# A feed-forward block with its first product formed transposed, and its RMS scale moved behind the second product

## The chip, the cores and the metric

The kernel runs on one core of a Trainium2 chip. The metric is the device time of one execution in microseconds, the median of several runs. PE is TensorE, DVE is VectorE, ACT is ScalarE, POOL is GpSimd, SP is SyncE, which here only issues transfers.

## What is computed

One layer of a hybrid decoder trunk on x of 256 rows (tokens) by 1024 channels, in float32. The attention and convolution branches and their merge come first; the change lies in the feed-forward block behind them and in the last norm:

```python
x = x + merged @ w_out[l]
h = rmsnorm(x, g_ffn[l])
x = x + jnp.square(jax.nn.relu(h @ w_ff1[l])) @ w_ff2[l]
return rmsnorm(x, g_final)
```

Here rmsnorm(x, g) is x times the inverse root of mean(x*x) + 1e-6 of its row, times g; w_ff1 is 1024 x 4096 and w_ff2 is 4096 x 1024.

## The kernel before

**Products.** Every float32 product is made from three products in the type float32r: each operand is split into a high part (a cast) and a low part (the rest). The function products (L755) issues for one 128-row slice k of the contraction the three matmuls low x high (L759), high x high (L760) and high x low (L763). The stationary operand, loaded by a weight load of its own for every matmul, is a 128 x 128 tile of the activations (a_hi, a_lo, b_hi or b_lo: transposed, channels on partitions, 256 tokens along the row); the moving operand is 512 columns of the weights. The result stands as tokens x columns in one bank of PSUM.

**Weights.** They come in units of 512 channels x 512 columns (1 MB), in four slots. SP loads a unit into raw, ACT casts it to w_hi (L358, in the loop L502), DVE subtracts to w_lo (L528, in the loop L716), PE uses it and counts the semaphore used. A unit is 2 token tiles x 4 slices x 3 = 24 matmuls.

**Feed-forward block.** The 4096 hidden columns are taken in 8 blocks of 512. A block has two units of the first product (b_hi and b_lo with w_ff1, 1024 channels) and two of the second (the hidden block with w_ff2). The sums of the second product stay in banks 0 to 3 for all blocks; four matmuls with zeros (L963) open them. The first product of block 0 stands ahead of the loop (L949). The loop (L965) runs 7 times: in turn i it forms the first product of block i + 1 (j = 0 and 1, banks 6 and 7) and the second product of block i (j = 2 and 3). The second product of the last block follows the loop (L986).

**Hidden values.** ACT applies relu with the inverse RMS of the row as scale (L484, rows of tokens, tile nat); POOL squares them (L340, L344); PE transposes them into banks 4 and 5, eight 128 x 128 transposes (L955, by L746), behind unit j = 0 of the next turn; ACT casts them to a_hi (L491), DVE subtracts to a_lo (L709). The inverse RMS comes from POOL (L327) out of sums of squares that ACT and DVE make (L478, L699).

**The end.** For each token tile and half of the columns DVE adds the second product to the residual (L727) and multiplies by the last gain (L729), ACT sums squares (L514), POOL makes the inverse root, DVE and ACT scale (L740, L518), and SP and ACT store.

**Order.** There is no scheduler: each engine runs its own list in the order written, and semaphores hold it. In the loop the lists of ACT, DVE and PE have one section for each j.

Of the kernel before, what the change touches and what calls it, by code (L numbers as in the profile page):

```python
# [6 lines left out]
P = 128  # L7
T = 256
# [9 lines left out]
W = 512  # L18
# [54 lines left out]
def build(nc, x, g_mix, w_in, b_glu, w_dw, b_dw, ln_g, ln_b, w_conv_pw, b_conv_pw,  # L73
# [28 lines left out]
    with ExitStack() as ctx:  # L102
# [41 lines left out]
        half_neg = sb("half_neg", [P, TT])  # L144
        rstd = sb("rstd", [P, 3 + TT, TT])
# [10 lines left out]
        bias_raw = gfin_bc  # L156
        silu_x = zn[:, :, :].rearrange("p t c -> p (t c)").rearrange("p (c t) -> p c t", c=CC)
# [85 lines left out]
        sq_hidden = sem("sq_hidden")  # L243
        f_tr = sem("f_tr")
# [60 lines left out]
        def _(pool):  # L305
# [43 lines left out]
        def _(act):  # L349
# [71 lines left out]
            for n in range(U_LOOP):  # L421
# [46 lines left out]
                if n in (U_OUT + 3, U_FF):  # L468
                    half = 0 if n == U_OUT + 3 else 1
                    act.wait_ge(h_tr, half + 1)  # L470
                    for c in range(4):
                        k = 4 * half + c
                        nc.scalar.activation(b_hi[:, k], chunks(TB)[:, c], ACT.Copy,
                                             scale=vec[:, V_GFFN + k:V_GFFN + k + 1]).then_inc(h_hi, 1)
# [12 lines left out]
            def hidden_high(blocks):  # L487

                for t in range(TT):
                    act.wait_ge(f_tr, blocks * 2 + (t - 1))  # L490
                    nc.scalar.copy(a_hi[:, 0:4, t * P:t * P + P], tile_chunks(TB, t)).then_inc(f_hi, 1)  # L491

            act.wait_ge(used, U_LOOP)
            act.wait_ge(rstd_made, 3)
            relu_out()
            with act.Fori(0, FB - 1) as i:
                for j in range(4):
# [5 lines left out]
                    if j == 0:  # L503
                        hidden_high(i + 1)
                    if j == 1:
                        act.wait_ge(used, i * 4 + (U_LOOP + 2))
                        act.wait_ge(sq_hidden, i + 1)
                        relu_out()
            hidden_high(FB)
# [512 lines left out]
```

## Time and profile before

| | us |
|---|---|
| median of 3 runs (381.32 to 382.54) | 382.37 |
| the profiled execution | 381.17 |
| span of its trace, first to last instruction | 379.4 |
| PE busy, of the span | 358.9 (95%) |
| DVE busy | 236.5 (62%) |
| ACT busy | 175.6 (46%) |
| POOL busy | 27.4 (7%) |
| mean granted clock of TensorE | 0.993 |

Busy time is the share in which an engine has an instruction under way. Matmuls are pipelined, so their records overlap and are longer than the time from one start to the next; what a matmul costs in a stream is read from the distance of the starts. PE stands for matmuls, PEld for the weight loads beside them. In a timeline "[3.01 <-PE ps L763]" means that the engine was idle for 3.01 us and that the instruction of that line ended it.

### The profile page before, as it was taken

What the parts mean: (1) busy time and instruction counts of PE and PEld (TensorE: products, weight loads), DVE (VectorE), ACT (ScalarE), POOL (GpSimd) and SP (SyncE); (2) the same over time, 40 slices, a digit from 0 to 9 for tenths busy, and PEclk for the clock granted to TensorE, in tenths of its full rate; (3) what the DMA queues carried; (4) which work ended last, traced back from release to release, by engine and by line L of the source; (5) the groups of instructions that cost most, each with busy time, mean ns of one, the idle gap of its engine ahead of it and who ended that gap; (6) DMA issues with size and microseconds to landing.
All of it is one profiled execution on the core that took longest, in us unless ns stands there. A gap on an engine that the chain in (4) does not pass through costs nothing.

```text
span 379.4 us, 4474 instructions
## 1 busy us (share of the span) xinstructions
PE 358.9 (95%) x1699; PEld 293.1 (77%) x1700; DVE 236.5 (62%) x297; ACT 175.6 (46%) x203; POOL 27.4 (7%) x27
## 2 busy tenths in 40 slices
PE   6899999999999768999999999999999999999983
PEld 3688888777788656888887888888888888888872
DVE  1882799698899968994652453716337362453444
ACT  3775455644484415344544623636064371624323
POOL 2000000000040000000021100101010010100100
PEclk9999999999999989999999999999999999999998
DMA  8999275342353433649343472663926448360002
GB/s 297 374 342 325 60 235 156 107 149 93 96 212 116 167 111 111 200 149 316 112 135 140 171 234 101 226 213 111 313 91 233 138 163 279 111 221 0 0 0 111
DMA packets 31864, 63.70 MB, mean 168 GB/s; under 512 B 1098, under 2 KB 1258, under 8 KB 31852
## 3 DMA queue, kind: packets, MB, share of 16 engines
q1 hardware_dynamic: 31548, 63.00, 49.1%
q10 hardware_dynamic: 304, 0.53, 0.4%
q8 instruction: 8, 0.13, 0.1%
q14 instruction: 4, 0.03, 0.0%
HBM read 62.48 MB, written 1.05 MB: 167 GB/s over the span
## 4 chain that ended last, share of the span: by engine, by line
PE 74%; DVE 18%; DMA 3%; issue 2%; ACT 2%; SPq 0%; POOLq 0%; POOL 0%; ACTq 0%; DVEq 0%
PE ps L759 23%; PE ps L760 23%; PE ps L763 23%; DVE conv L565 9%; DVE w_lo L528 5%; PE ps L746 4%; DMA raw<-in_w_in_dram 3%; PE ps L821 1%; DVE smax L571 1%; DVE zn L642 1%; ACT w_hi L358 1%; PE ps L824 0%; DVE o_nat L587 0%; DVE zn L646 0%; DVE smax L573 0%
## 5 line engine op out<-in xcount | busy, mean ns | idle before, releaser
L759 PE MATMUL ps<-w_hi,a_lo 128*128 128x512 f32 x304 | 119.8, 394 | 4.0 <-DVE a_lo L540 2.2
L763 PE MATMUL ps<-w_lo,a_hi 128*128 128x512 f32 x304 | 118.5, 390 | 0.3 <-DVE w_lo L545 0.3
L760 PE MATMUL ps<-w_hi,a_hi 128*128 128x512 f32 x304 | 118.3, 389 | 0.0
L716 DVE TENSOR_TENSOR w_lo<-raw,w_hi 128x2048 fp32r<-128x2048 f32 x28 | 63.6, 2307 | 40.1 <-ACT w_hi L502 40.1
L528 DVE TENSOR_TENSOR w_lo<-raw,w_hi 128x2048 fp32r<-128x2048 f32 x29 | 66.2, 2287 | 6.0 <-ACT w_hi L358 5.9
L759 PEld LDWEIGHTS ps<-w_hi,a_lo 128*128 128x128 f32 x304 | 57.1, 188 | 16.1 <-DVE w_hi L534 2.4
L358 ACT CAST w_hi<-raw 128x2048 fp32r<-128x2048 f32 (+1 forms) x30 | 56.3, 1882 | 25.1 <-PE ps L763 22.2
L763 PEld LDWEIGHTS ps<-w_lo,a_hi 128*128 128x128 f32 x304 | 57.1, 188 | 12.8 <-DVE w_lo L545 0.8
L760 PEld LDWEIGHTS ps<-w_hi,a_hi 128*128 128x128 f32 x304 | 57.1, 188 | 11.3
L759 PE MATMUL ps<-w_hi,b_lo 128*128 128x512 f32 x160 | 63.7, 398 | 0.5 <-ACT nat L484 0.5
L760 PE MATMUL ps<-w_hi,b_hi 128*128 128x512 f32 x160 | 62.6, 391 | 0.0
L763 PE MATMUL ps<-w_lo,b_hi 128*128 128x512 f32 x160 | 62.5, 391 | 0.0
L502 ACT CAST w_hi<-raw 128x2048 fp32r<-128x2048 f32 x28 | 52.8, 1913 | 3.4 <-PE ps L763 3.4
L565 DVE SCALAR_TENSOR_TENSOR conv<-z,dw,conv 128x256 f32<-128x256 f32 x120 | 50.7, 502 | 0.0
L709 DVE TENSOR_TENSOR a_lo<-ps,a_hi 128x512 fp32r<-128x512 f32 x16 | 10.3, 686 | 52.1 <-ACT a_hi L491 52.1
L491 ACT CAST a_hi<-ps 128x512 fp32r<-128x512 f32 x16 | 8.6, 589 | 67.4 <-PE ps L746 67.4
L759 PEld LDWEIGHTS ps<-w_hi,b_lo 128*128 128x128 f32 x160 | 30.3, 189 | 6.9 <-ACT nat L484 1.0
L763 PEld LDWEIGHTS ps<-w_lo,b_hi 128*128 128x128 f32 x160 | 30.2, 189 | 6.4
L760 PEld LDWEIGHTS ps<-w_hi,b_hi 128*128 128x128 f32 x160 | 30.2, 189 | 5.9
L344 POOL TENSOR_TENSOR nat<-nat 128x1024 f32<-128x1024 f32 x7 | 13.3, 1894 | 136.2 <-ACT nat L484 136.2
L484 ACT ACTIVATE nat<-ps,rstd 128x512 f32<-128x512 f32 x16 | 10.1, 686 | 26.9 <-PE ps L763 26.9
L746 PE MATMUL ps<-ident,nat 128*128 128x128 f32 x112 | 14.3, 272 | 0.0
(104 smaller groups left out, 188.4 us busy)
## 6 DMA issues: line engine op xcount, KB each, us to landing
raw<-in_w_ff_dram SPq DMA_DIRECT2D x32, 1024.0 KB, 5.5
raw<-in_w_in_dram SPq DMA_DIRECT2D x17, 1024.0 KB, 5.3
raw<-in_w_out_dram SPq DMA_DIRECT2D x4, 1024.0 KB, 5.1
raw<-in_w_attn_up_dram SPq DMA_DIRECT2D x2, 1024.0 KB, 5.0
raw<-in_w_conv_pw_dram SPq DMA_DIRECT2D x2, 1024.0 KB, 5.6
res<-in_x_dram SPq DMA_DIRECT2D x2, 512.0 KB, 3.7
raw<-in_w_in_dram SPq DMA_DIRECT2D x2, 512.0 KB, 6.7
gfin_bc<-in_g_final_dram SPq DMA_DIRECT2D x1, 512.0 KB, 5.8
```

Source lines behind the costliest of these rows:

```text
L344: nc.gpsimd.tensor_tensor(nat[:, :, W:D], nat[:, :, 0:W], nat[:, :, 0:W], ALU.mult).then_inc(sq_hidden, 1)
L358: nc.scalar.copy(w_hi[:, n % SLOTS, part], raw[:, n % SLOTS, part]).then_inc(hi_made, 1)
L484: last = nc.scalar.activation(nat[:, t, 0:W], ps[:, SB0 + t], ACT.Relu, scale=rstd[:, 2, t:t + 1])
L502: nc.scalar.copy(w_hi[:, slot], raw[:, slot]).then_inc(hi_made, 1)
L528: nc.vector.tensor_tensor(w_lo[:, n % SLOTS], raw[:, n % SLOTS], w_hi[:, n % SLOTS].bitcast(F32), ALU.subtract).then_inc(lo_made, 1)
L565: nc.vector.scalar_tensor_tensor(out=conv[:, c], in0=z[:, c, tap:tap + T], scalar=dw[:, m:m + 1], in1=conv[:, c], op0=ALU.mult, op1=ALU.ad ...
L709: nc.vector.tensor_tensor(a_lo[:, 0:4, tok], tile_chunks(TB, t), a_hi[:, 0:4, tok].bitcast(F32), ALU.subtract).then_inc(f_lo, 1)
L716: nc.vector.tensor_tensor(w_lo[:, slot], raw[:, slot], w_hi[:, slot].bitcast(F32), ALU.subtract).then_inc(lo_made, 1)
L746: return nc.tensor.transpose(dst, src, ident[0:src.shape[0], 0:src.shape[0]])
L759: nc.tensor.matmul(dst, lo[:, tok], w_hi[:, slot, k], start=start, stop=False)
L760: nc.tensor.matmul(dst, hi[:, tok], w_hi[:, slot, k], start=False, stop=False)
L763: return nc.tensor.matmul(dst, hi[:, tok], w_lo[:, slot, k], start=False, stop=stop)
```

## The change

The first product of the feed-forward block changes sides: a new function up takes a 128 x 128 tile of the weights as the stationary operand and 256 columns (all tokens) of b_hi or b_lo as the moving one. Its result is the hidden block with hidden columns on partitions and tokens along the row, in the first 256 columns of banks 4 to 7, one bank for each 128 hidden columns. So a unit of the first product is 4 column groups x 4 slices x 3 = 48 matmuls of 256 columns. The transposes of the hidden values are gone.

Relu has no scale any more; it is taken in two halves of two banks each, the first as soon as two of the four banks are complete (semaphore ff1_half). The square moves from POOL to DVE, and the high and low parts are taken from the square in SBUF. The last block goes to b_hi and b_lo instead of a_hi and a_lo. The row's scale, squared (rsq, a reciprocal of mean square plus epsilon), multiplies the sums of the second product at the end, in the step that adds the residual. The transposes of the residual ahead of the block use banks 0 to 3 instead of 4 and 5.

```diff
@@ POOL
             inverse_root(1, ln_var[:], 2)
-            inverse_root(2, ms[:, 1], 3)
-
-            pool.wait_ge(relu_made, 1)
-            nc.gpsimd.tensor_tensor(nat[:, :, W:D], nat[:, :, 0:W], nat[:, :, 0:W], ALU.mult).then_inc(sq_hidden, 1)
-            with pool.Fori(1, FB) as i:
-                pool.wait_ge(relu_made, i + 1)
-                pool.wait_ge(f_tr, i * 2)
-                nc.gpsimd.tensor_tensor(nat[:, :, W:D], nat[:, :, 0:W], nat[:, :, 0:W], ALU.mult).then_inc(sq_hidden, 1)
@@ ACT
-            def relu_out():
-
-                for t in range(TT):
-                    last = nc.scalar.activation(nat[:, t, 0:W], ps[:, SB0 + t], ACT.Relu, scale=rstd[:, 2, t:t + 1])
-                last.then_inc(relu_made, 1)
...
+            def relu_out(blocks, units):
+
+                for half in range(2):
+                    if half == 0:
+                        act.wait_ge(ff1_half, blocks)
+                    else:
+                        act.wait_ge(used, units)
+                    pair = slice(2 * half, 2 * half + 2)
+                    nc.scalar.activation(hid[:, pair], ps[:, TB + 2 * half:TB + 2 * half + 2, 0:T],
+                                         ACT.Relu).then_inc(relu_made, 1)
+
+            def hidden_high(dst, blocks):
+
+                act.wait_ge(square_made, blocks)
+                nc.scalar.copy(dst[:, 0:4], hid_sq).then_inc(f_hi, 1)
@@ ACT, loop
                     if j == 0:
-                        hidden_high(i + 1)
+                        act.wait_ge(used, i * 4 + U_LOOP)
+                        hidden_high(a_hi, i + 1)
                     if j == 1:
-                        act.wait_ge(used, i * 4 + (U_LOOP + 2))
-                        act.wait_ge(sq_hidden, i + 1)
-                        relu_out()
-            hidden_high(FB)
+                        act.wait_ge(square_made, i + 1)
+                        relu_out(i + 2, i * 4 + (U_LOOP + 2))
+            hidden_high(b_hi, FB)
@@ DVE
+            def hidden_square(blocks):
+
+                dve.wait_ge(relu_made, blocks * 2)
+                dve.wait_ge(f_lo, blocks - 1)
+                nc.vector.tensor_tensor(hid_sq, hid, hid, ALU.mult).then_inc(square_made, 1)
...
                     if j == 0:
-                        hidden_low(i + 1)
-            hidden_low(FB)
+                        hidden_low(a_hi, a_lo, i + 1)
+                    if j == 1:
+                        hidden_square(i + 2)
+            hidden_low(b_hi, b_lo, FB)
+            dve.wait_ge(rsq_made, 1)
@@ DVE, end
-                    nc.vector.tensor_tensor(res[:, t, part], ps[:, 2 * t + col], res[:, t, part], ALU.add).then_inc(y_made, 1)
+                    nc.vector.scalar_tensor_tensor(out=res[:, t, part], in0=ps[:, 2 * t + col], scalar=rsq[:, t:t + 1],
+                                                   in1=res[:, t, part], op0=ALU.mult, op1=ALU.add).then_inc(y_made, 1)
@@ PE
+            def up(slot, j, between=None, place=0):
+
+                for c in range(4):
+                    cols = slice(c * P, c * P + P)
+                    for k in range(HK):
+                        dst, kk = ps[:, TB + c, 0:T], HK * j + k
+                        nc.tensor.matmul(dst, w_hi[:, slot, k, cols], b_lo[:, kk], start=kk == 0, stop=False)
+                        nc.tensor.matmul(dst, w_hi[:, slot, k, cols], b_hi[:, kk], start=False, stop=False)
+                        last = nc.tensor.matmul(dst, w_lo[:, slot, k, cols], b_hi[:, kk], start=False, stop=kk == KD - 1)
+                    if j == 1 and c == 1:
+                        last.then_inc(ff1_half, 1)
...
+                last.then_inc(used, 1)
@@ PE, loop
-                    if j == 0:
-                        pe.wait_ge(relu_made, i + 1)
+                    if j < 2:
+                        if j == 0:
+                            pe.wait_ge(relu_made, i * 2 + 2)
+                        up(j, j)
+                        continue
...
-                    if j == 0:
-                        pe.wait_ge(sq_hidden, i + 1)
-                        hidden_transposed()
-
-            pe.wait_ge(sq_hidden, FB)
-            hidden_transposed()
+
             weights(U_LAST + 1)
+            pe.wait_ge(f_lo, FB)
```

Where instructions move: on PE in the loop, between unit j = 0 and unit j = 1. Before, eight transposes stand there (L746, ident is the identity); names behind "<-" are moving operand, then stationary operand:

```order
L759 MATMUL ps<-w_hi,b_lo 128x512
L760 MATMUL ps<-w_hi,b_hi 128x512
L763 MATMUL ps<-w_lo,b_hi 128x512
L746 MATMUL ps<-ident,nat 128x128 [waits sq_hidden]
L746 MATMUL ps<-ident,nat 128x128 x7
L968 REGISTER_ALU
L759 MATMUL ps<-w_hi,b_lo 128x512 [waits lo_made,hi_made]
```

After, at the same place (the lines have other numbers in the changed kernel):

```order
L965 MATMUL ps<-b_lo,w_hi 128x256
L966 MATMUL ps<-b_hi,w_hi 128x256
L967 MATMUL ps<-b_hi,w_lo 128x256
L985 REGISTER_ALU
L965 MATMUL ps<-b_lo,w_hi 128x256 [waits lo_made,hi_made]
```

The two units follow each other with nothing between them, and the operands have changed sides.

On PE behind the loop, before:

```order
L763 MATMUL ps<-w_lo,a_hi 128x512
L965 REGISTER_ALU
L965 COMPARE_AND_BRANCH
L746 MATMUL ps<-ident,nat 128x128 [waits sq_hidden]
L746 MATMUL ps<-ident,nat 128x128 x7
L759 MATMUL ps<-w_hi,a_lo 128x512 [waits f_lo,lo_made,hi_made]
```

And after:

```order
L773 MATMUL ps<-w_lo,a_hi 128x512
L982 REGISTER_ALU
L982 COMPARE_AND_BRANCH
L769 MATMUL ps<-w_hi,b_lo 128x512 [waits f_lo,lo_made,hi_made]
L770 MATMUL ps<-w_hi,b_hi 128x512
```

The last unit of the second product now stands directly behind the loop; it waits for f_lo as before, which DVE counts when the hidden values are split.

On DVE at the head of the loop, before:

```order
L712 ISA
L716 TENSOR_TENSOR w_lo<-raw,w_hi 128x2048 [waits hi_made]
L708 ISA
L709 TENSOR_TENSOR a_lo<-ps,a_hi 128x4x128 [waits f_hi] x2
L715 REGISTER_ALU
L716 TENSOR_TENSOR w_lo<-raw,w_hi 128x2048 [waits hi_made]
```

And after, with the square (L709 of the changed kernel) behind the second split, where it waits for the relu of the next block:

```order
L722 TENSOR_TENSOR w_lo<-raw,w_hi 128x2048 [waits hi_made]
L713 REGISTER_ALU
L714 TENSOR_TENSOR a_lo<-nat,a_hi 128x1024 [waits f_hi]
L721 REGISTER_ALU
L722 TENSOR_TENSOR w_lo<-raw,w_hi 128x2048 [waits hi_made]
L707 ISA
L709 TENSOR_TENSOR nat<-nat 128x1024 [waits f_lo,relu_made]
L721 REGISTER_ALU
L722 TENSOR_TENSOR w_lo<-raw,w_hi 128x2048 [waits hi_made]
```

The splits of the units for the next turn (j = 2 and 3) stand behind that square in DVE's list.

## Rows read from the trace of the kernel before

**Rows 1.** The page's table of busy time: busy us, share, instructions.

```profile
PE 358.9 (95%) x1699; PEld 293.1 (77%) x1700; DVE 236.5 (62%) x297; ACT 175.6 (46%) x203; POOL 27.4 (7%) x27
```

**Rows 2.** Busy time in one turn: us, PE, PEld, DVE, ACT, POOL, PEclk, DMA, GB/s.

```profile
252.40:275.00 22.60, 22.60 (x105) 18.82 (x104) 10.37 (x6) 9.67 (x8) 1.90 (x1) 1.00 0.57 184
```

**Rows 3.** Timeline of PE in the loop: start us, us, engine, line, operation, tiles.

```profile
209.99 0.39 PE L759 MATMUL ps<-w_hi,b_lo 128*128 128x512 f32 x1
...
221.55 0.39 PE L759 MATMUL ps<-w_hi,a_lo 128*128 128x512 f32 x1
```

**Rows 4.** Timeline of ACT over one turn of the loop.

```profile
275.66 1.07 ACT L491 CAST a_hi<-ps 128x512 fp32r<-128x512 f32 x2 [9.40 <-PE ps L746]
...
281.55 1.27 ACT L484 ACTIVATE nat<-ps,rstd 128x512 f32<-128x512 f32 x2 [3.01 <-PE ps L763]
282.71 3.71 ACT L502 CAST w_hi<-raw 128x2048 fp32r<-128x2048 f32 x2
...
298.31 1.07 ACT L491 CAST a_hi<-ps 128x512 fp32r<-128x512 f32 x2 [9.40 <-PE ps L746]
```

**Rows 5.** Timeline of PE between the loop's units j = 0 and j = 1.

```profile
274.79 0.39 PE L763 MATMUL ps<-w_lo,b_hi 128*128 128x512 f32 x1
275.03 1.03 PE L746 MATMUL ps<-ident,nat 128*128 128x128 f32 x8
275.82 0.48 PE L759 MATMUL ps<-w_hi,b_lo 128*128 128x512 f32 x1
```

**Rows 6.** Timeline of PE ahead of the loop.

```profile
199.72 0.39 PE L763 MATMUL ps<-w_lo,b_hi 128*128 128x512 f32 x1
200.18 0.81 PE L963 MATMUL ps<-zero_b 128*128 128x512 bf16 x3
201.47 0.50 PE L759 MATMUL ps<-w_hi,b_lo 128*128 128x512 f32 x1 [0.48 <-ACT nat L484]
```

**Rows 7.** Timeline of PE behind the loop.

```profile
359.97 0.39 PE L763 MATMUL ps<-w_lo,a_hi 128*128 128x512 f32 x1
...
362.29 0.47 PE L759 MATMUL ps<-w_hi,a_lo 128*128 128x512 f32 x1 [1.06 <-DVE a_lo L709]
362.60 0.39 PE L760 MATMUL ps<-w_hi,a_hi 128*128 128x512 f32 x1
```

**Rows 8.** Timeline of DVE in the turn of rows 4.

```profile
284.65 6.78 DVE L716 TENSOR_TENSOR w_lo<-raw,w_hi 128x2048 fp32r<-128x2048 f32 x3 [3.78 <-ACT w_hi L502]
```

**Rows 9.** Groups by line and shape: busy us, mean ns, idle before.

```profile
L484 ACT ACTIVATE nat<-ps,rstd 128x512 f32<-128x512 f32 x16 | 10.1, 686 | 26.9 <-PE ps L763 26.9
...
L727 DVE TENSOR_TENSOR res<-ps,res 128x512 f32<-128x512 f32 x4 | 2.8, 692 | 4.7 <-PE ps L763 4.7
...
L587 DVE TENSOR_TENSOR o_nat<-ps,rinv 128x128 f32<-128x128 f32 x8 | 1.9, 283 | 0.0
...
L605 DVE SCALAR_TENSOR_TENSOR z<-ps,vec,conv 128x256 f32<-128x256 f32 x4 | 1.7, 483 | 7.4 <-ACT conv L432 7.4
...
L549 DVE TENSOR_TENSOR w_lo<-raw,w_hi 128x1024 fp32r<-128x1024 f32 x1 | 1.2, 1219 | 0.0
...
L358 ACT CAST w_hi<-raw 128x1024 fp32r<-128x1024 f32 x1 | 1.1, 1050 | 0.9 <-DMA raw<-in_w_in_dram 0.9
```

**Rows 10.** Timeline of loads and matmuls in the attention's last product, at 84.7 us.

```profile
84.58 0.30 PEld L851 LDWEIGHTS ps<-v_nat,probs_t 128*128 128x128 f32 x2
...
84.58 0.33 PE L851 MATMUL ps<-v_nat,probs_t 128*128 128x64 f32 x2
```

**Rows 11.** Timeline of weight loads ahead of the loop, beside rows 6.

```profile
199.95 0.55 PEld L963 LDWEIGHTS ps<-zero_b 128*128 128x128 bf16 x4 [0.26 <-issue]
```

**Rows 12.** Busy time and granted clock behind the convolution, columns as in rows 2.

```profile
137.90:138.40 0.50, 0.50 (x3) 0.36 (x2) 0.50 (x2) 0.00 (x0) 0.00 (x0) 0.50 0.00 0
```

**Rows 13.** Timeline of PE in the same stretch.

```profile
137.94 0.63 PE L760 MATMUL ps<-w_hi,b_hi 128*128 128x512 f32 x1
138.37 0.46 PE L763 MATMUL ps<-w_lo,b_hi 128*128 128x512 f32 x1
```

More of the change, by code:

```diff
@@ L144, in build @@
         half_neg = sb("half_neg", [P, TT])
+        rsq = sb("rsq", [P, TT])
         rstd = sb("rstd", [P, 3 + TT, TT])
@@ L242, in build @@
         relu_made = sem("relu_made")
-        sq_hidden = sem("sq_hidden")
-        f_tr = sem("f_tr")
+        ff1_half = sem("ff1_half")
+        square_made = sem("square_made")
+        rsq_made = sem("rsq_made")
         f_hi = sem("f_hi")
@@ L472, in _ @@
                         k = 4 * half + c
-                        nc.scalar.activation(b_hi[:, k], chunks(TB)[:, c], ACT.Copy,
+                        nc.scalar.activation(b_hi[:, k], chunks(2 - 2 * half)[:, c], ACT.Copy,
                                              scale=vec[:, V_GFFN + k:V_GFFN + k + 1]).then_inc(h_hi, 1)
@@ L479, in _ @@
                                              accum_out=sq_sum[:, 1, t:t + 1]).then_inc(sq_made, 1)
-            def relu_out():
-                for t in range(TT):
-                    last = nc.scalar.activation(nat[:, t, 0:W], ps[:, SB0 + t], ACT.Relu, scale=rstd[:, 2, t:t + 1])
-                last.then_inc(relu_made, 1)
[L487 to L494, printed above, removed]
-            relu_out()
+            def relu_out(blocks, units):
[10 more added lines that the diff above has]
+                nc.scalar.copy(dst[:, 0:4], hid_sq).then_inc(f_hi, 1)
+            act.wait_ge(sq_made, 2 * TT)
+            relu_out(1, U_LOOP)
             with act.Fori(0, FB - 1) as i:
@@ L686, in _ @@
                         dve.wait_ge(h_hi, k // 2 * 2 + 2)
-                        nc.vector.scalar_tensor_tensor(out=b_lo[:, k], in0=chunks(TB)[:, c],
+                        nc.vector.scalar_tensor_tensor(out=b_lo[:, k], in0=chunks(2 - 2 * half)[:, c],
                                                        scalar=vec[:, V_GFFN + k:V_GFFN + k + 1],
@@ L699, in _ @@
                     nc.vector.tensor_scalar(ms[:, 1], sq_sum[:, 1, 0:TT], 1.0 / D, EPS, ALU.mult, ALU.add).then_inc(ms_made, 1)
+                    dve.wait_ge(ms_made, 3)
+                    nc.vector.reciprocal(rsq[:], ms[:, 1]).then_inc(rsq_made, 1)
                 if n + AHEAD < U_LOOP + AHEAD_LOOP:
@@ L947, in _ @@
                          place=1 if half == 1 else HK - 1, tiles=True)
+            def up(slot, j, between=None, place=0):
[8 more added lines that the diff above has]
+                        last.then_inc(ff1_half, 1)
+                    if c == place and between is not None:
+                        between()
+                last.then_inc(used, 1)
             for half in range(2):
                 pe.wait_ge(h_lo, 4 * half + 4)
-                unit(U_FF + half, b_hi, b_lo, HK * half, lambda t: SB0 + t, half == 0, half == 1,
-                     (lambda: res_transposed(1)) if half == 0 else None, place=1)
-            def hidden_transposed():
-                for t in range(TT):
-                    for c in range(4):
-                        last = transpose(tile_chunks(TB, t)[:, c], nat[:, t, W + c * P:W + c * P + P])
-                    last.then_inc(f_tr, 1)
+                weights(U_FF + half)
+                up((U_FF + half) % SLOTS, half, (lambda: res_transposed(1)) if half == 0 else None)
             for bank in range(4):
```

31 lines of the change are left out of this document (13 added, 18 removed).

## Prediction

> **What bounds the kernel now.** First comes the page's busy table [rows 1]: PE is busy for 95% of the span, every other engine for far less. That alone does not tell whether PE is packed tightly, since matmul records overlap, so next come the stretches. In one turn of the feed-forward loop [rows 2] PE is busy for the whole 22.60 us at a granted clock of 1.00, the upper of its two levels (2.4 GHz), while DVE works 10.37, ACT 9.67 and POOL 1.90 us. So in the loop only the number of PE steps and the time between their starts count, not the work of the other three engines, as long as they come in time. The DMA engines are busy for 0.57 of it, so the weights arrive in time for a turn that is some per cent shorter.
>
> How fast PE goes is read from starts, not from the records' lengths (0.39 us each, overlapping). In [rows 3] the product that starts at 209.99 and the one that starts at 221.55 are 51 products apart: 11.56 / 51 = 0.2267 us per 512-column product, with its own weight load beside it. The turn itself is 298.31 - 275.66 = 22.65 us [rows 4]. It holds 4 units of 24 products, 96 x 0.2267 = 21.76 us; the other 0.89 us are the eight transposes of the hidden rows, which [rows 5] shows between two products: 274.79 + 0.23 = 275.02 to 275.82, plus the late start of the product behind them.
>
> Outside the loop there are two PE gaps. Ahead of it, PE waits for the two relu steps [rows 6]: the last product starts at 199.72 and ends at 199.95, four zero products fill some 0.9 us, and the first loop product comes at 201.47 with its load of 0.11 still to run, so the products are 201.58 - 199.95 = 1.63 us apart. Behind the loop [rows 7] the last product ends at 359.97 + 0.23 = 360.20 and the next stream begins at 362.60 - 0.23 = 362.37: 2.17 us of transposes, the wait for the split of the hidden values (1.06 us of idle time, ended by DVE's L709) and a fresh load.
>
> **The change, part by part.** *Transposes gone.* The first product is now formed transposed, so nothing is left to transpose: 8 transposes x 0.111 = 0.89 us in each of 7 turns, all on PE, which is the bound: 7 x 0.89 = 6.23 us saved.
>
> *End of the loop.* Relu, square and split of the last block no longer depend on PE's transposes and can run under the two units ahead of the last one. In the old trace two weight casts follow the relu pair on ACT (3.71 us) and DVE splits three slots in 6.78 us, 2.26 each [rows 4, 8]. In the last turn two slots are left to split. Counted from the end of the relu, ACT has the two casts, to 3.7, then the cast of the hidden values, 1.05 [rows 9], to 4.8; DVE has the square of 1.22 (as the split of as many elements [rows 9]), which hides under the first cast, then two splits from 1.9 on, to 6.4, then the hidden split of 1.22, to 7.6 us. PE meanwhile has two units ahead of it, 2 x 5.44 = 10.9 us, of which the relu takes 0.9: 10.0. The hidden values are ready with 2.4 us to spare, so the whole 2.17 us go.
>
> *Start of the loop.* Half of the relu now runs before the last product ends, the other half behind it. The pair takes 1.27 us [rows 4], one takes 0.69 [rows 9]: 0.58 us saved. The four zero products stay and nearly fill what is left.
>
> *Scale moved to the end.* The inverse RMS is no longer waited for ahead of the relu (it was done long before, so nothing is saved). Its square is a reciprocal of two numbers per partition on DVE, off the path. At the end the plain addition (0.69 us, 512 columns) becomes a scaled one. A scaled step of 256 columns takes 0.48, and a plain step grows from 0.283 at 128 to 0.692 at 512 columns, 1.07 ns per column [rows 9]; 0.48 + 256 x 0.00107 = 0.75, so 0.06 us more for the last one, which stands on the path; the earlier ones lie beside products.
>
> *Work on ACT, DVE and POOL.* POOL loses eight squares of 1.9 us, DVE gains eight of 1.22, relu and split get about as long as before in sum; DVE goes from 10.4 to about 11.5 us per turn of 22. DVE's square now waits in its queue for the relu, and behind it stand the splits of the next turn's first two slots. By the same count these end 0.9 + 4.2 = 5.1 and 7.3 us behind the second unit of a turn and are wanted 10.9 and 16.3 us behind it: two units of second product hide them and it costs nothing; without that cover each us late would be paid 7 times.
>
> *The first product itself* is the open term. 16 units of 24 products of 512 columns become 16 units of 48 of 256 columns: 384 x 226.7 ns against 768 x c. No change if c = 113.3 ns; each ns beyond costs 0.77 us. The trace has no such product, so c is bounded by rows. From below: a weight load goes with every product, and loads of this size with a short product (64 columns) between them follow each other every 0.30 - 0.19 = 0.11 us [rows 10] (one load's record is 0.19 long); I take 111 ns as the floor of c. That is also above the 106.7 ns that 256 columns take at 2.4 GHz. From above: 512 columns at 2.4 GHz are 213.3 ns, and 226.7 are seen; if the 13.3 ns are paid by every product whatever its width, c = 106.7 + 13.3 = 120. What are these 13.3 ns? Not the load that runs beside: behind the product of 199.72 no load starts until 199.95 [rows 6, 11], and it took 0.23 all the same. And at the lower level (1.2 GHz, a granted clock of 0.50 [rows 12]), behind the slow transposes of the convolution, two products start 138.37 - 137.94 = 0.43 us apart [rows 13], which is 512 / 1.2 = 426.7 ns with nothing on top. An extra step between products would show there too. So it looks more like a limit on how fast the columns come in at full clock, which grows with the columns: 113.3. I take c = 115, near that end: 768 x 1.7 = 1.3 us lost.
>
> Sum: -6.23 - 2.17 - 0.58 + 0.06 + 1.3 = -7.6 us. The profiled execution took 381.17 us (span 379.4 and 1.8 around it) and would take 373.6; it lies 1.2 us under the median of 382.37, so on the median the forecast is **374.8 us**.
>
> **The rivals.** *A, the extra is paid per product* (c = 120): 5.1 us lost, -8.9 + 5.1 = -3.8, 378.6 us. For it: the 13.3 ns are there in every steady pair. Against it: the row at half clock.
>
> *B, the load is the floor* (c = 111): -8.9 - 1.8 = -10.7, 371.7 us. For it: [rows 10]. Against it: it needs the 13.3 ns to vanish with narrower products. The Trainium skill (TensorE: Matmul & The Clock Gate, section Back-to-back issue gap) gives N/2.4 + 2.5 ns between warm matmuls, 109 ns for 256 columns. By that the sum would be 3.2 us lower than with 113.3, about 370; the trace disagrees with the rule at 512 columns, 226.7 against 216.
>
> *C, slower: reading both operands becomes the bound.* Per product PE now reads 512 moving and 128 stationary columns in 226.7 ns. If one rate is shared by both, 256 + 128 columns take 226.7 x 384 / 640 = 136 ns, and 768 x 22.7 = 17.4 us are lost: +8.5, 390.9 us. It decides from c = 113.3 + 8.9 / 0.768 = 125 ns on. Against it stands the product without a load beneath it, which was no faster. In its extreme the load hides under nothing (111 + 107 ns per product) and the kernel takes over 450 us; but then a 512-column product would take 213 + 111 = 324 ns, not 227 [rows 3]. The Trainium skill (same page, section Why this matters for your kernels) advises keeping all dimensions at 512 or more for efficiency; that advice speaks for C, and no row here tests it.
>
> *D, the new wait bites.* DVE's square waits for the relu and holds up the weight splits; PE then waits for them in each turn. 1.1 us per turn would eat the 7.6. The count above leaves over 5 us of slack, so this is unlikely; it would give about 382.
>
> **How the numbers follow.** Forecast (c from 112 to 118) 0.52, A 0.24, B 0.06, C 0.13 with its extreme, D 0.05. Faster by over 0.3% (1.1 us, about what a measurement of this kernel can tell from no change): forecast, A and B, 0.82. Within 0.3%: D, 0.05. Slower: C, 0.13. The range runs from B with a little off for the spread of the runs (1.2 us), 371.5, past A with as much on top, 380.0; C and D are left out.
>
> **What would show it.** Starts of the 256-column products 0.113 to 0.117 us apart and a turn of 21.8 to 22.0 us say the forecast is right; 0.120 and 22.4 say A; 0.111 says B; 0.136 and 23.9 say C. No PE idle time over 0.1 us in the loop or between its end and the last unit says that the waits are as counted; PE idle time that ends with w_lo says D. If the start gap stays at 1.6 us or the end gap at 2.2 us, that term was wrong.

## The result, and the profile after

| | before | after |
|---|---|---|
| median, us | 382.13 (381.32 to 382.54) | 378.54 (377.72 to 378.95) |
| ratio, 95% interval | | 0.991 [0.989, 0.994] |
| profiled execution, us | 381.17 | 378.52 |
| span of its trace, us | 379.4 | 376.7 |

The median of before is that of four runs here; the forecast was counted from three (382.37 us). The changed kernel is 3.6 us faster, where 7.6 were forecast. That is rival A almost to the number (378.6 us).

The busy table of after, and its groups of products and of the hidden steps (line, engine, operation, tiles | busy us, mean ns of one | idle us before them and what ended them), answer to [rows 1, 9]:

```profile
PE 357.7 (95%) x2019; PEld 307.7 (82%) x2020; DVE 245.9 (65%) x298; ACT 174.7 (46%) x195; POOL 9.6 (3%) x18
...
L965 PE MATMUL ps<-b_lo,w_hi 128*128 128x256 f32 x256 | 72.6, 284 | 0.0
...
L709 DVE TENSOR_TENSOR nat<-nat 128x1024 f32<-128x1024 f32 x7 | 8.6, 1225 | 46.4 <-ACT nat L485 46.4
L485 ACT ACTIVATE nat<-ps 128x512 f32<-128x512 f32 x16 | 9.6, 598 | 60.4 <-PE ps L967 60.4
```

PE is still the bound, and POOL has lost its squares. The long idle times of DVE and ACT there cost nothing as long as PE doesn't wait. The windows of after (busy time in a stretch) show that it doesn't: one turn of the loop, to be held against [rows 2] (columns: us, then busy us and instructions of PE, PEld, DVE, ACT and POOL, granted clock, DMA share, GB/s).

```profile
214.20:236.60 22.40, 22.40 (x146) 20.51 (x145) 11.53 (x6) 9.58 (x7) 0.00 (x0) 1.00 0.59 195
```

PE is busy all through at a granted clock of 1.00. How long a turn takes is read from ACT's timeline, from the second half of one relu to the same step a turn later, as [rows 4] was for before:

```profile
214.41 0.60 ACT L485 ACTIVATE nat<-ps 128x512 f32<-128x512 f32 x1 [2.28 <-PE ps L967]
...
236.83 0.60 ACT L485 ACTIVATE nat<-ps 128x512 f32<-128x512 f32 x1 [2.28 <-PE ps L967]
```

The turn is 236.83 - 214.41 = 22.42 us; the prediction had named 21.8 to 22.0 for the forecast and 22.4 for A. PE's timeline of after says why, and shows the start of the loop as well, the place of [rows 6]:

```profile
201.28 0.28 PE L967 MATMUL ps<-b_hi,w_lo 128*128 128x256 f32 x1
201.40 0.28 PE L965 MATMUL ps<-b_lo,w_hi 128*128 128x256 f32 x1
201.52 0.28 PE L966 MATMUL ps<-b_hi,w_hi 128*128 128x256 f32 x1
201.64 0.28 PE L967 MATMUL ps<-b_hi,w_lo 128*128 128x256 f32 x1
201.99 0.81 PE L980 MATMUL ps<-zero_b 128*128 128x512 bf16 x3
202.61 0.38 PE L965 MATMUL ps<-b_lo,w_hi 128*128 128x256 f32 x1
202.83 0.28 PE L966 MATMUL ps<-b_hi,w_hi 128*128 128x256 f32 x1
202.95 0.28 PE L967 MATMUL ps<-b_hi,w_lo 128*128 128x256 f32 x1
```

The 256-column products start 0.12 us apart (120 ns in 727 of 759 distances of the whole trace). Between the last one ahead of the zero products and the first behind them, 0.95 us are left of the 1.63: the last ends at 201.64 + 0.12 = 201.76, the first loop product starts at 202.83 - 0.12 = 202.71.

The other gap, that of [rows 7], is gone. In PE's timeline of after the first product with the last hidden block (b_lo) follows its predecessor by 359.64 - 359.42 = 0.22 us, and DVE's timeline shows the split for it ended at 355.77 + 1.22 = 356.99, 2.65 us before it is wanted:

```profile
359.42 0.39 PE L773 MATMUL ps<-w_lo,a_hi 128*128 128x512 f32 x1
359.64 0.39 PE L769 MATMUL ps<-w_hi,b_lo 128*128 128x512 f32 x1
```

```profile
355.77 1.22 DVE L714 TENSOR_TENSOR b_lo<-nat,b_hi 128x1024 fp32r<-128x1024 f32 x1
```

The stages of the two profiles add up so: seven turns 7 x (22.42 - 22.65) = -1.61, the end of the loop -2.17, its start -0.68, the 96 narrow products ahead of the loop +0.64 (6.7 ns each), and the tail behind the last product +0.05. That is -3.77 us, and the medians say -3.6.

The two profiled executions differ by only 2.65 us, because one stretch that the change doesn't touch ran differently. Behind PE's wait for the convolution the clock fell in both, and stayed down longer in the profile of after. Windows of the same 11.2 us, of before and then of after:

```profile
130.20:141.40 11.20, 6.11 (x25) 4.97 (x25) 8.19 (x17) 3.05 (x3) 0.70 (x1) 0.85 0.44 160
```

```profile
130.20:141.40 11.20, 6.07 (x19) 5.04 (x19) 8.19 (x17) 3.05 (x3) 0.70 (x1) 0.70 0.43 152
```

The mean granted clock is 0.85 and 0.70, and PE gets 25 matmuls done in one and 19 in the other. In the timelines behind it, the products are 0.43 us apart until 138.4 in before and until 141.1 in after. This is worth some 1.2 us: the twelfth product behind the transposes starts at 140.52 us in before and at 141.72 in after, although after had begun the transposes 0.24 us earlier. Whether it is chance or comes with the change was the second question for the experiments.

### The profile page after: what moved, and what is told of

The parts are those of the page before. It is cut to its first block, busy times and chain, and to the rows that moved or that the text cites. A ratio compares the mean times of both kernels' runs of the same rounds, so it can differ in the third digit from the quotient of the medians.

```text
span 376.7 us, 5090 instructions
## 1 busy us (share of the span) xinstructions
PE 357.7 (95%) x2019; PEld 307.7 (82%) x2020; DVE 245.9 (65%) x298; ACT 174.7 (46%) x195; POOL 9.6 (3%) x18
## 4 chain that ended last, share of the span: by engine, by line
PE 75%; DVE 19%; issue 2%; DMA 2%; ACT 1%; SPq 0%; POOLq 0%; POOL 0%; DVEq 0%
PE ps L769 15%; PE ps L773 15%; PE ps L770 15%; DVE conv L564 9%; PE ps L965 8%; PE ps L966 8%; PE ps L967 8%; DVE w_lo L527 5%; PE ps L756 3%; DMA raw<-in_w_in_dram 2%; PE ps L831 1%; DVE a_lo L539 1%; DVE smax L570 1%; DVE zn L641 1%; PE ps L834 0%
## 5 line engine op out<-in xcount | busy, mean ns | idle before, releaser
L965 PE MATMUL ps<-b_lo,w_hi 128*128 128x256 f32 x256 | 72.6, 284 | 0.0
L966 PE MATMUL ps<-b_hi,w_hi 128*128 128x256 f32 x256 | 72.4, 283 | 0.0
L967 PE MATMUL ps<-b_hi,w_lo 128*128 128x256 f32 x256 | 72.4, 283 | 0.0
L965 PEld LDWEIGHTS ps<-b_lo,w_hi 128*128 128x128 f32 x256 | 49.1, 192 | 0.6 <-ACT nat L485 0.3
L966 PEld LDWEIGHTS ps<-b_hi,w_hi 128*128 128x128 f32 x256 | 49.1, 192 | 0.3
L967 PEld LDWEIGHTS ps<-b_hi,w_lo 128*128 128x128 f32 x256 | 49.1, 192 | 0.0
L709 DVE TENSOR_TENSOR nat<-nat 128x1024 f32<-128x1024 f32 x7 | 8.6, 1225 | 46.4 <-ACT nat L485 46.4
L485 ACT ACTIVATE nat<-ps 128x512 f32<-128x512 f32 x16 | 9.6, 598 | 60.4 <-PE ps L967 60.4
L769 PE MATMUL ps<-w_hi,b_lo 128*128 128x512 f32 x48 | 19.9, 415 | 0.0
L773 PE MATMUL ps<-w_lo,b_hi 128*128 128x512 f32 x48 | 19.4, 405 | 0.0
L770 PE MATMUL ps<-w_hi,b_hi 128*128 128x512 f32 x48 | 19.4, 405 | 0.0
```

Source lines behind the costliest of these rows:

```text
L769: nc.tensor.matmul(dst, lo[:, tok], w_hi[:, slot, k], start=start, stop=False)
L770: nc.tensor.matmul(dst, hi[:, tok], w_hi[:, slot, k], start=False, stop=False)
L773: return nc.tensor.matmul(dst, hi[:, tok], w_lo[:, slot, k], start=False, stop=stop)
L965: nc.tensor.matmul(dst, w_hi[:, slot, k, cols], b_lo[:, kk], start=kk == 0, stop=False)
L966: nc.tensor.matmul(dst, w_hi[:, slot, k, cols], b_hi[:, kk], start=False, stop=False)
L967: last = nc.tensor.matmul(dst, w_lo[:, slot, k, cols], b_hi[:, kk], start=False, stop=kk == KD - 1)
```

## The experiments

Three theories stood at the start. **S**: each float32r product pays about 13 ns on top of its columns at full clock, whatever its width (227 = 213 + 13, 120 = 107 + 13). **L**: the extra grows with the columns, and 120 is a floor set by something else, the weight load first of all. **G**: some of the lost gain went into the low-clock stretch behind the convolution. Times of a few of the runs include added work; they are named there.

**e0_after: the changed kernel again.**

> The changed kernel again, for a tighter interval and for the granted clock of each run. Theory S (each float32r product costs its columns at full clock plus 13 ns, whatever its width): 378.5 us, 3.8 below the kernel before. Theory G (part of the missing gain is a longer stretch at half clock behind the convolution, which the change does not touch): the runs with a mean granted clock of 0.987 lie some 1 us below those with 0.982, and before shows the same scatter.

Measured: 378.17 us (377.27 to 379.04) against 381.89 (380.78 to 382.67), ratio 0.990 [0.988, 0.991]. The gain of 3.6 to 3.7 us stands. Single runs of either kernel are up to 1.9 us apart. Of the kernel before, those at a mean granted clock of 0.985 or 0.986 took 382.3 to 382.7 us, those at 0.990 to 0.993 took 380.8 to 381.9; of after the order by clock is less clean (377.27 at 0.990, 377.87 at 0.994, 378.37 at 0.981, 379.04 at 0.987).

**e1_widths: the price of a product by its width.** Extra products ahead of the loop's zero products, and again behind the last result, where PE has waited; run(count, n) issues so many products of n moving columns, each with a load of its own:

```diff
+            for n in (512, 448, 384, 320, 256, 192, 128):
+                run(16, n)
+            for n in (512, 256, 128):
+                run(16, n, "bf16")
+            run(8, 256, "f32")
...
+            pe.wait_ge(out_made, TT)
+            run(4, 512)
+            run(6, 256)
+            run(16, 512)
+            run(16, 256)
```

> The changed kernel with rows of extra products ahead of the loop, 16 of each width, each with its own weight load, and more behind the last output step, after a pause; the kernel's result does not use them. Theory S: starts 227, 200, 173, 147 and 120 ns apart at 512, 448, 384, 320 and 256 columns (columns / 2.4 + 13.3), then a floor of 111 set by the loads at 192 and 128. Theory L (the extra grows with the columns, and 120 ns is what a weight load needs): 227, 198, 170, 142 and 120, and 120 at 192 and 128 as well. bf16 products should show 215, 109 and 56 ns at 512, 256 and 128. At half clock, after the pause, both say 427 and 213 ns at 512 and 256.

Measured (distance of the starts once steady, ns; the run took 410.6 us with the added products):

| columns | 512 | 448 | 384 | 320 | 256 | 192 | 128 |
|---|---|---|---|---|---|---|---|
| float32r, full clock | 227 | 203 | 173 | 147 | 120 | 111 | 112 |
| columns / 2.4 GHz | 213 | 187 | 160 | 133 | 107 | 80 | 53 |
| bfloat16, full clock | 216 | | | | 109 | | 56 |
| float32r, half clock | 427 | | | | 213 | | |

The stretch behind the pause, at half clock and then back at full, in PE's timeline and in the windows of e1_widths (the row of the timeline begins with the 512-column products and runs on into narrower ones):

```profile
399.80 3.09 PE L984 MATMUL ps<-b_hi 128*128 128x512 f32 x9 [2.95 <-DVE res L750]
```

```profile
399.70:402.40 2.70, 2.60 (x8) 2.22 (x9) 0.04 (x1) 0.28 (x1) 0.00 (x0) 0.50 0.53 190
403.50:405.00 1.50, 1.50 (x8) 1.23 (x8) 0.00 (x0) 0.00 (x0) 0.00 (x0) 1.00 0.01 3
```

From 512 down to 256 columns the extra is 13 to 16 ns and doesn't shrink with the columns; in proportion 384 columns would take 170 and 320 would take 142. So S is right on what a product costs at these widths, and L falls. At a granted clock of 0.50 nothing is paid on top, at 512 as at 256 columns. The row at half clock was read rightly; it does not tell what is paid at full clock. Below 256 columns a floor of 111 ns shows, as [rows 10] had suggested.

**e2_natural: the change without its narrow products.** The first product goes back to 512 columns of the weights as the moving operand; relu reads the two banks as they then lie, and everything else of the change stays. The hidden block is taken as if it were transposed, which it is not: this kernel leaves the layer's values out and serves for its time alone.

```diff
-                for c in range(4):
-                    cols = slice(c * P, c * P + P)
+                for t in range(TT):
...
-                        nc.tensor.matmul(dst, w_hi[:, slot, k, cols], b_lo[:, kk], start=kk == 0, stop=False)
-                        nc.tensor.matmul(dst, w_hi[:, slot, k, cols], b_hi[:, kk], start=False, stop=False)
-                        last = nc.tensor.matmul(dst, w_lo[:, slot, k, cols], b_hi[:, kk], start=False, stop=kk == KD - 1)
+                        last = products(slot, k, b_hi[:, kk], b_lo[:, kk], TB + t, t, kk == 0, kk == KD - 1)
```

> The changed kernel with the first product again as 24 products of 512 columns per unit, all else as changed; its result lies with tokens on partitions but is taken as if transposed, so the hidden values are the wrong ones. It takes the rest of the change without its price. The prediction's sum without the open term: 8.9 us below the kernel before, 373.2 us, a turn of 21.76 us. If S or L holds, the changed kernel minus this one is 768 x 6.7 ns = 5.1 us. If the gains were smaller than counted, this one is above 374.5.

Measured: 372.34 us (371.99 to 373.17), ratio 0.975 [0.974, 0.977], 9.5 us below the kernel before. The prediction's terms without the product itself sum to -6.23 - 2.17 - 0.58 + 0.06 = -8.9. A turn of e2_natural in ACT's timeline:

```profile
212.24 0.60 ACT L485 ACTIVATE nat<-ps 128x512 f32<-128x512 f32 x1 [2.12 <-PE ps L773]
...
234.00 0.60 ACT L485 ACTIVATE nat<-ps 128x512 f32<-128x512 f32 x1 [2.12 <-PE ps L773]
```

It takes 21.76 us, which is 96 x 0.2267: nothing is left in it but products. So the gains were counted rightly, and 378.17 - 372.34 = 5.8 us is what 768 narrow products cost over 384 wide ones, by the medians; 768 x 6.7 ns are 5.1, and the runs at like clocks (377.27 and 377.87 at 0.990 and 0.994 against 371.99 to 372.90 at 0.991 and 0.992) are about 5.2 apart. The turns say the same: 7 x (22.42 - 21.76) + 96 x 0.0067 = 5.3 us.

**e3_pair: two of the three products in one.** If each product pays 13 ns, fewer and wider ones should win. b_lo and b_hi lie side by side, and one 512-column product with w_hi does the work of two narrow ones. The two sums then lie side by side in the bank: ACT copies one, DVE adds the other, and the relu moves into the squaring step.

```diff
-                        nc.tensor.matmul(dst, w_hi[:, slot, k, cols], b_lo[:, kk], start=kk == 0, stop=False)
-                        nc.tensor.matmul(dst, w_hi[:, slot, k, cols], b_hi[:, kk], start=False, stop=False)
+                        nc.tensor.matmul(ps[:, TB + c], w_hi[:, slot, k, cols], b_both[:, kk].rearrange("p a t -> p (a t)"),
+                                         start=kk == 0, stop=False)
```

> The changed kernel with low and high part of the activations side by side, so that the two products with the same high weights become one of 512 columns; the halves are added by DVE behind a copy by ACT, and relu goes into the square. 32 products per unit instead of 48: 16 of 512 and 16 of 256 columns. Theory S and L alike: 16 x 13.3 = 0.21 us saved per unit, a turn of 22.42 - 0.43 = 21.99 us, 3.4 us in all, less 0.7 for the added step ahead of the loop: 375.8 us. If the price of narrow products were in the loads, which are a third fewer here, beyond that: below 374.

Measured: 377.32 us (376.96 to 379.04), ratio 0.989 [0.987, 0.991], 0.9 us below after in the same series of runs, where 2.4 were expected. PE's timeline of e3_pair:

```profile
209.00 0.28 PE L973 MATMUL ps<-b_both,w_lo 128*128 128x256 f32 x1
209.11 0.40 PE L971 MATMUL ps<-b_both,w_hi 128*128 128x512 f32 x1
209.34 0.28 PE L973 MATMUL ps<-b_both,w_lo 128*128 128x256 f32 x1
209.46 0.40 PE L971 MATMUL ps<-b_both,w_hi 128*128 128x512 f32 x1
209.70 0.28 PE L973 MATMUL ps<-b_both,w_lo 128*128 128x256 f32 x1
209.82 0.40 PE L971 MATMUL ps<-b_both,w_hi 128*128 128x512 f32 x1
```

From the first wide product to the third there are 0.71 us, so a pair takes 0.354 us and not 0.227 + 0.120 = 0.347. A wide product in turn with a narrow one takes 235 to 240 ns. The turn is 22.24 us instead of 21.99, and the start gap is back at 1.6 us, since the loop now waits for DVE's addition as well.

**e4_grouped: the same pairs, wide and narrow ones in groups.** Four wide, then four narrow per column group; and the first loop product waits only for the half of the hidden values that frees its bank.

```diff
+                    if block is not None and c % 2 == 0:
+                        pe.wait_ge(relu_made, block * 2 + c // 2 + 1)
+                    for k in range(HK):
+                        kk = HK * j + k
+                        nc.tensor.matmul(ps[:, TB + c], w_hi[:, slot, k, cols], b_both[:, kk].rearrange("p a t -> p (a t)"),
+                                         start=kk == 0, stop=False)
                     for k in range(HK):
...
+                        last = nc.tensor.matmul(ps[:, TB + c, T:2 * T], w_lo[:, slot, k, cols], b_hi[:, kk], start=False,
+                                                stop=kk == KD - 1)
```

> The pair kernel (e3) with the products of one group of 128 hidden columns in another order: first the four of 512 columns, then the four of 256, and the first unit of a turn waits for the two halves of the hidden block one after the other. In e3 a pair took 0.354 us instead of 0.227 + 0.120 = 0.347. If changing the width from one product to the next costs the 7 ns, a turn falls from 22.24 to 22.04 us and the gap ahead of the loop from 1.6 to 0.9: 2.1 us below e3, 375.2 us. If every 512-column product behind a transposed result costs it, the turn stays and only the gap falls: 376.6.

Measured: 375.26 us (374.52 to 376.16), ratio 0.985 [0.982, 0.987]; 375.2 had been expected. (From here on the runs are of a later series, in which the kernel before was 0.5 us faster at the median than beside e0_after and e3_pair. By the ratios this is 1.8 us below after, by the medians 2.9.) The number is met in part by luck: it was counted as 2.1 us below e3_pair, and by the ratios it is 1.5. PE's timeline of e4_grouped around the start of the loop:

```profile
199.81 1.04 PE L991 MATMUL ps<-zero_b 128*128 128x512 bf16 x4
200.49 1.26 PE L973 MATMUL ps<-b_both,w_hi 128*128 128x512 f32 x4
201.59 0.64 PE L977 MATMUL ps<-b_both,w_lo 128*128 128x256 f32 x4
202.07 1.09 PE L973 MATMUL ps<-b_both,w_hi 128*128 128x512 f32 x4
203.00 0.63 PE L977 MATMUL ps<-b_both,w_lo 128*128 128x256 f32 x4
203.47 0.86 PE L973 MATMUL ps<-b_both,w_hi 128*128 128x512 f32 x3
```

Four of each take 203.47 - 202.07 = 1.40 us, 0.350 a pair, where 0.354 was seen in turn and 0.347 counted. The turn is 22.13 us; it was to fall from 22.24 to 22.04, and about half of that came. So the order accounts for a part of the 7 ns and not for all: within a group a wide product still takes 232 ns in the mean, not 227. The wait ahead of the loop has gone as expected: the wide products follow the zero products at once.

**e5_fill: work for PE while it waits for the convolution.** After plus 22 products of zeros, whose sums are thrown away, behind the last product ahead of that wait.

```diff
+                    for _ in range(22):
+                        nc.tensor.matmul(ps[:, SB0 + 1], zero_b[:, 0:P], zero_b[:], start=True, stop=True)
```

> The changed kernel with 22 products of zeros in the wait for the convolution, where PE stands idle for 5.1 us; nothing uses them. Theory G (the scatter of both kernels, and part of the difference between single profiles, is the stretch at half clock behind that wait): the granted clock stays at its upper level there, the runs lie closer together and 1 to 2 us lower, about 376.7. If the half clock costs nothing on the path: 378.2 as before.

Measured: 375.73 us (374.92 to 376.9), ratio 0.986 [0.983, 0.988], 1.6 us below e0_after by the ratios and 2.4 by the medians. PE's timeline of e5_fill, and its windows:

```profile
130.27 0.39 PE L773 MATMUL ps<-w_lo,a_hi 128*128 128x512 f32 x1
130.50 4.92 PE L909 MATMUL ps<-zero_b 128*128 128x512 bf16 x22
135.74 1.09 PE L756 MATMUL ps<-ident,conv 128*128 128x128 f32 x8 [0.31 <-DVE conv L564]
136.59 0.47 PE L769 MATMUL ps<-w_hi,b_lo 128*128 128x512 f32 x1
136.90 0.39 PE L770 MATMUL ps<-w_hi,b_hi 128*128 128x512 f32 x1
137.13 0.39 PE L773 MATMUL ps<-w_lo,b_hi 128*128 128x512 f32 x1
...
139.19 0.39 PE L773 MATMUL ps<-w_lo,b_hi 128*128 128x512 f32 x1
```

```profile
130.20:141.40 11.20, 10.89 (x54) 6.97 (x53) 9.07 (x18) 3.05 (x3) 0.70 (x1) 1.00 0.41 158
```

Without the filling, PE's timeline of after reads at the same place:

```profile
135.50 1.12 PE L756 MATMUL ps<-ident,conv 128*128 128x128 f32 x4 [5.13 <-DVE conv L564]
...
138.97 0.63 PE L770 MATMUL ps<-w_hi,b_hi 128*128 128x512 f32 x1
139.40 0.63 PE L773 MATMUL ps<-w_lo,b_hi 128*128 128x512 f32 x1
...
141.72 0.39 PE L773 MATMUL ps<-w_lo,b_hi 128*128 128x512 f32 x1
```

PE stands idle for 5.13 us, and the products behind it are 0.43 us apart. With the filling the granted clock stays at 1.00 and they are 0.23 apart from the second on. From the first transpose to the twelfth product behind the transposes it takes 139.19 - 135.74 = 3.45 us with the filling and 141.72 - 135.50 = 6.22 without, 2.8 us more in these two profiles. So G is right that the stretch at half clock costs time: some 2 us by the runs, though that is not much more than the spread of the filled kernel's own runs (mean clock 0.992 to 0.998, 2.0 us), which did not come closer together as G had expected. It costs the kernel before something too (0.85 in its window), so this is not a cost of the change, and the runs don't settle whether the change makes the stretch longer.

**e6_grouped_fill: e4_grouped and e5_fill together.**

```diff
+                    for _ in range(22):
+                        nc.tensor.matmul(ps[:, SB0 + 1], zero_b[:, 0:P], zero_b[:], start=True, stop=True)
...
+                        nc.tensor.matmul(ps[:, TB + c], w_hi[:, slot, k, cols], b_both[:, kk].rearrange("p a t -> p (a t)"),
+                                         start=kk == 0, stop=False)
```

> e4 and e5 together: if both hold, 373.7 us; if only the one or the other, 375 to 376.6.

Measured: 373.14 us (372.94 to 373.27), ratio 0.979 [0.976, 0.981]: 8 us below the kernel before and 4 to 5 below after (by ratios, by medians), with all five runs within 0.33 us. It is the fastest of the kernels that compute the whole layer.

**e7_probe, e8_load, e9_edge: what the 13 ns belong to.** Three runs with extra products (397.98, 407.03 and 404.81 us with them). The first mixes widths, takes fewer stationary columns, fewer rows, and the moving operand in two pieces:

```diff
+            for _ in range(8):
+                run(1, 512)
+                run(1, 256)
+            for _ in range(3):
+                run(4, 512)
+                run(4, 256)
+            run(16, 256, width=64)
+            run(16, 256, rows=64)
+            run(16, 256, split=True)
+            run(16, 192, width=64)
+            run(16, 192, width=32)
```

> The changed kernel with extra products ahead of the loop that nothing uses. 512 and 256 columns in turn, then four and four: if the change of width costs, 354 ns a pair in turn and nearer 347 in fours. 256 columns with a stationary operand of 64 columns, of 64 rows, and with the moving columns in two pieces: if the 13 ns of a product belong to its load, less than 120 ns with half a load; if they belong to the moving stream, 120 in all three. 192 columns with a load of 64 or 32 columns: 80 + 13 = 93 ns if the floor of 111 is the load, 111 otherwise.

Measured: in turn, pairs of 345, 358 and 357 ns, mean 353, as in e3_pair; in fours, 1.39 to 1.42 us for four pairs, 349 to 354 a pair, where 347 had been expected. So the probe doesn't show that the change of width is what makes a pair dearer. At 256 columns: 113 ns with 64 stationary columns, 120 with 64 rows, 119 for two pieces. So rows and the shape of the moving operand don't matter, and the number of stationary columns, which is the size of the product's own weight load, does. At 192 columns a load of 64 or 32 columns brings 88 ns, where 128 took 111 (e1_widths): the floor belongs to the float32r load of 128 columns. Fewer stationary columns also mean fewer rows of the result, but writing those is not the price: bfloat16 products write as many rows and start 109 ns apart at 256 columns and 56 at 128 (e1_widths). That called for a test at the other widths:

```diff
+            for n in (512, 384, 256):
+                for width in (128, 96, 64, 32):
+                    run(14, n, width)
```

> The changed kernel with extra products ahead of the loop that nothing uses: 14 each of 512, 384 and 256 moving columns, with stationary operands of 128, 96, 64 and 32 columns. If the 13 ns on top of the columns are the price of a product's own load, they shrink with the stationary columns and are the same for each width: at 512 columns 227, 223, 220 and 217 ns, at 384 columns 173, 170, 167 and 163, at 256 columns 120, 117, 113 and 110. If they are the price of a product as such, the stationary columns change nothing: 227, 173 and 120 ns.

and, since that went against the expectation, for one around the edge:

```diff
+            for width in (32, 128):
+                for n in (512, 320, 288, 264, 256, 248, 224):
+                    run(14, n, width)
```

> The changed kernel with 196 extra float32r products in place of nothing, right behind the last product of the feed-forward block's start (their sums are thrown away by the zero products behind them): 14 each of 512, 320, 288, 264, 256, 248 and 224 moving columns, first with 32 stationary columns, then with 128. Theory E (the extra is 6.7 ns for every begun 256 columns, and a load of 128 columns adds up to 6.7 more at 256 and below): starts apart by 227, 147, 133, 123, 113, 110 and 100 ns with 32 stationary columns; with 128 the same from 264 columns on, then 120 at 256. Theory P (with a small load the extra grows evenly with the columns, 2.6 ns for 100 columns): 227, 142, 128, 117, 113, 110 and 99 with 32. Theory S (13.3 ns with every product of full load): 227, 147, 133, 123, 120, 117 and 111 with 128. The time itself says nothing but that about 27 us of products were added.

Measured (mean distance of the starts, ns; 512, 384 and 256 from e8_load, the rest from e9_edge; with 128 stationary columns the products of 512 settle at 227 over their row and those of 256 at the 120 given, with 32 the products of 512 stay between 229 and 234 to the end):

| moving columns | 512 | 384 | 320 | 288 | 264 | 256 | 248 | 224 |
|---|---|---|---|---|---|---|---|---|
| 128 stationary columns | 229 | 173 | 146 | 131 | 120 | 120 | 115 | 111 |
| 32 stationary columns | 231 | 173 | 146 | 131 | 120 | 113 | 113 | 103 |
| columns / 2.4 GHz | 213 | 160 | 133 | 120 | 110 | 107 | 103 | 93 |

PE's timeline of e8_load, three of its groups, and of e9_edge, the two of 264 columns (the stationary tile is written ahead of the moving one, 128*64; the last record's length is subtracted before dividing): (0.88 - 0.28) / 5 = 0.120, (0.96 - 0.28) / 6 = 0.113, (1.09 - 0.40) / 3 = 0.23, (1.12 - 0.28) / 7 = 0.120 and (1.00 - 0.28) / 6 = 0.120.

```profile
224.69 0.88 PE L983 MATMUL ps<-b_hi 128*128 128x256 f32 x6
```

```profile
227.84 0.96 PE L983 MATMUL ps<-b_hi 128*64 128x256 f32 x7
```

```profile
212.28 1.09 PE L983 MATMUL ps<-b_hi 128*32 128x512 f32 x4
```

```profile
222.24 1.12 PE L983 MATMUL ps<-b_hi 128*128 128x264 f32 x8
```

```profile
208.81 1.00 PE L983 MATMUL ps<-b_hi 128*32 128x264 f32 x7
```

From 264 to 384 columns the size of the load makes no difference, and 10 to 13 ns are paid beyond the columns; at 512 a small load saves nothing either (231 against the settled 227). That the product's own load is their price is refuted there. From 256 down to 224 columns a small load saves 2 to 8 ns. None of the expectations gives the whole table: the extra is neither one constant nor a share of the columns. The price of a product is thus measured at every width that matters here; what makes it up stays open.

## Why the prediction was wrong, point by point

**What bounds the kernel**: right. PE is busy through the whole turn after as before, and e2_natural shows a turn that is 96 products and nothing else.

**Transposes, end of the loop**: right. The turn falls by the eight transposes (21.76 us in e2_natural), and the 2.17 us at the end have gone, with 2.65 us to spare where 2.4 were counted.

**Start of the loop**: 0.68 us saved, 0.58 counted.

**Scale moved to the end**: right. In DVE's timeline of after the scaled step of the last quarter takes the 0.75 us that were worked out:

```profile
370.72 0.75 DVE L736 SCALAR_TENSOR_TENSOR res<-ps,rsq,res 128x512 f32<-128x512 f32 x1 [0.99 <-PE ps L773]
```

**The new wait on DVE** (rival D): it is there and costs nothing, as counted. DVE is idle for 6.88 us ahead of the square and then still splits in time, since no product waits:

```profile
237.47 1.23 DVE L709 TENSOR_TENSOR nat<-nat 128x1024 f32<-128x1024 f32 x1 [6.88 <-ACT nat L485]
239.27 4.50 DVE L722 TENSOR_TENSOR w_lo<-raw,w_hi 128x2048 fp32r<-128x2048 f32 x2 [0.57 <-ACT w_hi L501]
```

**The first product itself**: here the prediction failed, by the size of one term. It took c = 115 ns and lost 1.3 us; c is 120 and the loss 768 x 6.7 = 5.1 us, which is 3.8 of the missing 4.0 us. The bounds of 111 and 120 held; the choice between them was wrong. It rested on one inference: the 13.3 ns are absent at half clock [rows 12, 13], an extra step between products would show there too, so they must grow with the columns. The row is right (427 and 213 ns in e1_widths), the inference is not: an extra can be paid at full clock alone and still not grow with the columns, as 16 ns at 448, 13 at 384 and 14 at 320 show. The Trainium skill (TensorE: Matmul & The Clock Gate, section Wait — 56ns, not 53.3ns?) describes just this pattern, a fixed cost of about 2.5 ns per matmul that shows only at the upper clock. For bfloat16 the runs agree with its figure (216, 109 and 56 ns). For float32r the pattern holds roughly, at five times the size. Read in time, it would have spoken against the inference.

**The other end of that inference**, that a load beneath a product doesn't matter [rows 6, 11], is true at 512 columns and not at 256: there, with a load of 32 or 64 columns, a product takes 113 ns, which is the very number that the forecast was built near; with the load of 128 that the changed kernel has, it takes 120. But 264 columns take 120 with either load, so this is no proof that the extra grows evenly.

**Rival C**, one rate shared by moving and stationary reads, is refuted: 384 columns with 128 stationary ones take 173 ns, as with 32, and the changed kernel's products take 120 ns and not 136.

**The rest of the range**: the prediction had put the run-to-run spread at 1.2 us without asking where it comes from. A part of it is the stretch at half clock behind the convolution: PE left it 1.2 us later in one profile than in the other, and the prediction used it as a source of rows and never priced it. Whether it is all of it stays open: with the wait filled, the runs of e6_grouped_fill lie within 0.33 us, those of e5_fill within 2.0.

## What to carry to other kernels

A stream's price per instruction must be taken at the very width that the change will use, or else from two widths at the same clock: one width cannot tell a constant from a rate, and an effect that vanishes at the lower clock may still be a constant at the upper one. When an operand is halved in width, count the extra per product twice before counting what the new form saves, and look for a form that puts two narrow products side by side, equal widths in groups. A wait that lets the clock fall costs more behind it than it shows, and cheap work for the idle engine can be worth about half as much as the change under study (here 1.6 to 2.4 us against 3.6).

## What the hardware showed that was not expected

- Wide and narrow products together cost more than the sum of their prices in rows of their own, 347 ns a pair: 353 in turn (e3_pair, e7_probe) and still 350 to 351 in groups of four in e4_grouped, 349 to 354 in e7_probe. What the rest belongs to is not shown.
- A load of 128 columns in place of 64 or 32 costs a 256-column product 7 ns (120 against 113) and a 264-column one none (120 and 120); at 192 columns it costs 23 (111 against 88).
- 22 products of zeros in a 5.13 us wait made the kernel 1.6 to 2.4 us faster: the granted clock stayed at 1.00 where it had been 0.50. The Trainium skill (TensorE: Matmul & The Clock Gate, section Why this matters for your kernels) advises against idle gaps between bursts of matmuls; these runs agree.
- A plain float32 product of 256 columns leaves two matmul records of 216 ns each (e1_widths), so it takes 432 ns, more than the 360 of the three float32r products that stand for it here.
